# A hybrid decoder layer: sample states and half of the late weights by casting transfers from GpSimd, and the fourth tile's gate and ple one step later

### What does this kernel compute?

```python
h = rms_norm(x, norm_pre); z = h @ w_in              # 1024 -> 3584 = 7 blocks of 512
su, sv, sg, rq, rk, rv, rg = split(z)                # su, sv through gelu
a_out = silu(sg) * (su * (tril(w_s) @ layer_norm(sv) + b_s))
# retention, chunks of 128:
#   scores = (q k^T) * decay; o = scores @ v + w_q * (q @ s_prev)
#   s = gamma^c * s_prev + k^T @ (w_kv * v)
b_out = silu(rg) * group_norm(o)
x = x + rms_norm(concat(a_out, b_out) @ w_out, norm_post)
x = x + sigmoid(x @ w_ple_gate) * (p @ w_ple_proj)   # "gate" and "ple"
```

### What does the change do?

- The 16 sample states no longer go through f32 buffers and casts on ScalarE and GpSimd. GpSimd issues 16 transfers that cast to bf16 on the way, eight in each of steps 5 and 6, into 16 buffers that are all held at once. SyncE loads only the f32 copies for the updates.
- The sample step has the order of an ordinary one: one transpose group for q and k, the 64 small matmuls in two blocks of 32 instead of eight pieces, the masks for the update (VM, KM) made by VectorE after vx and not before scm. The separate q7/k7 transposes and the 8 casts of ScalarE go.
- w_out rows 0 to 511 (k 0 to 3) and all of w_gate come by six casting transfers of 1 MB (f32) from GpSimd. w_out rows 512 to 1023 keep staging and casts. 12 staged loads and their casts (6 each on ScalarE and VectorE) go. The xT tile of position 4 is loaded right after the staged w_out chunks.
- gate(3) and ple(3), with their tanh, product and add, move from the order of position 4 into step 5, where the other steps have theirs.
- The scratch for the descriptors of transfers from GpSimd goes from 1024 to 4096.

```diff
-PLAIN_NAMES = [("wout", k) for k in range(8)] + [("wgate", k) for k in range(8)] + [("wple", k) for k in range(2)] + ["wsTs"]
+PLAIN_NAMES = [("wout", k) for k in range(4, 8)] + [("wple", k) for k in range(2)] + ["wsTs"]
 SLOT_OF = {n: i % NSTG for i, n in enumerate(STG_NAMES)}
-SLOT_OF.update({n: (len(STG_NAMES) + 2 + i) % 5 for i, n in enumerate(PLAIN_NAMES)})
+SLOT_OF.update({n: (1 + i) % 4 for i, n in enumerate(PLAIN_NAMES)})
 SLOT_LIST = [[n for n in STG_NAMES + PLAIN_NAMES if SLOT_OF[n] == i] for i in range(NSTG)]
 SLOT_USE = {n: j + 1 for names in SLOT_LIST for j, n in enumerate(names)}
 W_AT = {(nb, c): 4 * i + c + 1 for i, nb in enumerate(W_BLOCKS) for c in range(4)}
-PLAIN_AT = {n: 29 + (i // 2) for i, n in enumerate(PLAIN_NAMES[:18])}
+PLAIN_AT = {n: 29 + (i // 2) for i, n in enumerate(PLAIN_NAMES[:6])}
 XT_USE0 = len(SLOT_LIST[4]) - 3
+assert SLOT_LIST[4][-1][0] == "w"
...
-        S0b = [stb[:, 3072 + i * 512:3584 + i * 512] for i in range(4)]
+        S0B_AT = [11, 12, 13, 14, 15, 2, 3, 4, 5, None, 0, 1, 6, 7, 8, 9]
+        S0b = [SUB[2][:].bitcast(BF16)[:, 0:512] if j is None else stb[:, j * 512:(j + 1) * 512] for j in S0B_AT]
+        S0F_SI = {16: 7, 17: 9, 18: 10, 20: 12}
...
                 if pos == 4:
-                    e.wait_ge(dve_s["wsTs"], 1)
+                    e.wait_ge(wd, W_AT[SLOT_LIST[4][-1][1:]])
+                    e.wait_ge(wa, W_AT[SLOT_LIST[4][-1][1:]])
...
             def state_load(f):
...
                 i = f % 5
-                if f == 0:
-                    e.wait_ge(wd, 37)
-                    e.wait_ge(wa, 37)
-                if f == 3:
+                if f in S0F_SI:
+                    e.wait_ge(pe_s["si"], S0F_SI[f])
+                if f == 19:
                     e.wait_ge(dve_s["mixa"], 4)
-                if 5 <= f < 21:
-                    b = f - 5
-                    e.wait_ge(act_s["s0a"] if b % 2 == 0 else pool_s["s0p"], b // 2 + 1)
                 if f >= 21:
                     e.wait_ge(d_ss[i], 16 * len([b for b in range(f - 20) if (16 + b) % 5 == i]))
-                if f < 16:
-                    src = st_in[f].rearrange("h d e -> d h e")
-                else:
-                    gi, h = (f - 16) // 4, f % 4
-                    src = st_in[4 * gi:4 * gi + 4, h].rearrange("b d e -> d b e")
+                gi, h = (f - 16) // 4, f % 4
+                src = st_in[4 * gi:4 * gi + 4, h].rearrange("b d e -> d b e")
                 e.dma_start(out=h4(S0f[i]), in_=src).then_inc(d_st[i], 16)
...
-            for k in range(8):
+            for k in range(4, 8):
                 plain(("wout", k), w_out_v[:, k, :])
+            xT_load(4)
             e.dma_start(out=gpost[:], in_=gvec_d[:, 0:1024]).then_inc(d_c["ld_gpost"], 16)
-            for k in range(8):
-                plain(("wgate", k), w_gate_v[:, k, :])
             p_load(0)
             for k in range(2):
                 plain(("wple", k), w_ple_v[:, k, :])
             p_load(1)
             plain("wsTs", wsTs_d.rearrange("p g n -> p (g n)"))
             p_load(2)
-            xT_load(4)
             p_load(3)
...
-                if pos == SPOS - 1:
-                    for f in range(5):
-                        state_load(f)
-                if pos == SPOS:
-                    for f in range(5, 9):
-                        state_load(f)
                 if pos > SPOS:
                     for b in range(3 * (pos - SPOS - 1), min(16, 3 * (pos - SPOS - 1) + 1)):
                         state_store(b)
-                if pos > 5:
-                    y_store(u - 1)
+                y_store(u - 1)
                 if pos == SPOS:
-                    for f in range(9, 20):
+                    for f in range(16, 20):
                         state_load(f)
...
             def s_inter(b):
                 if b == 0:
                     e.wait_ge(dve_s["ot"], SPOS)
-                    e.wait_ge(act_s["qk7"], 1)
-                e.wait_ge(act_s["s0a"] if b % 2 == 0 else pool_s["s0p"], b // 2 + 1)
+                    e.wait_ge(act_s["qk"], SPOS + 1)
+                e.wait_ge(d_sb[b // 4], 64)
                 o4 = h4(gb(4))
                 for h in range(4):
-                    r = e.matmul(out=o4[:, h, 8 * b:8 * b + 8], lhsT=S0b[b % 4][:, h * 128:(h + 1) * 128], rhs=QK[sl(SPOS)][:, h, 8 * b:8 * b + 8],
+                    r = e.matmul(out=o4[:, h, 8 * b:8 * b + 8], lhsT=S0b[b][:, h * 128:(h + 1) * 128], rhs=QK[sl(SPOS)][:, h, 8 * b:8 * b + 8],
...
             ple(2)
             e.wait_ge(act_s["x1"], 4)
             qktr(4)
+            z(4, SV)
+            z(4, SU)
             e.wait_ge(dve_s["th"], 2)
-            gate(3)
-            z(4, SV)
-            e.wait_ge(act_s["th"], 4)
-            ple(3)
-            z(4, SU)
-            e.wait_ge(dve_s["th"], 4)
+            e.wait_ge(dve_s["d"], 4)
             scores(4)
...
                 sgu(u)
-                if pos > 5:
-                    e.wait_ge(act_s["dump"], u)
-                    e.wait_ge(dve_s["d"], u)
-                    gate(u - 1)
-                if pos == SPOS:
-                    q7tr()
+                if pos == 5:
+                    e.wait_ge(dve_s["th"], 3)
+                e.wait_ge(act_s["dump"], u)
+                e.wait_ge(dve_s["d"], u)
+                gate(u - 1)
                 z(pos, ZK)
-                if pos > 5:
-                    e.wait_ge(dve_s["mixa"], u + 1)
-                    e.wait_ge(dve_s["S"], prompt_tiles(u))
-                    ple(u - 1)
-                fill(pos, 2, 1)
-                if pos > 5:
-                    e.wait_ge(act_s["x1"], u)
-                    if pos == SPOS:
-                        e.wait_ge(act_s["qk7"], 1)
-                    mixtr(u)
-                z(pos, ZV)
+                e.wait_ge(dve_s["mixa"], u + 1)
+                e.wait_ge(dve_s["S"], prompt_tiles(u))
+                ple(u - 1)
+                fill(pos, 0, 1)
+                e.wait_ge(act_s["x1"], u)
                 if pos == 5:
                     e.wait_ge(act_s["qk"], 5)
-                    mixtr(u)
-                fill(pos, 2, 1)
-                if pos == 5:
-                    e.wait_ge(dve_s["th"], 3)
-                else:
-                    e.wait_ge(act_s["th"], u)
+                mixtr(u)
+                z(pos, ZV)
+                fill(pos, 0, 1)
+                e.wait_ge(act_s["th"], u)
                 out_half(u, 0)
                 e.wait_ge(act_s["mx"], u + 1)
-                if pos == SPOS:
-                    k7tr()
-                else:
-                    qktr(pos)
+                qktr(pos)
                 out_half(u, 1)
-                fill(pos, 3, 1)
+                fill(pos, 0, 1)
                 z(pos, SV)
-                fill(pos, 2)
-                if pos == 5:
-                    e.wait_ge(dve_s["mixa"], 5)
-                else:
-                    e.wait_ge(dve_s["th"], u)
+                e.wait_ge(dve_s["th"], u)
                 scores(pos)
+                fill(pos, 8)
                 z(pos, SU)
-                fill(pos, 2)
                 if pos != SPOS:
-                    if pos == 5:
-                        e.wait_ge(dve_s["S"], 5)
                     uu(pos)
                     e.wait_ge(dve_s["ot"], u + 1)
                     if pos > SPOS:
                         e.wait_ge(dve_s["s1"], 16 - len(upd))
                     oo(pos)
+                fill(pos, 8)
                 z(pos, RG)
-                fill(pos, 2)
-                fill(pos, 4)
                 if pos == SPOS:
                     s_out()
...
             def s0(b):
-                e.wait_ge(d_st[b % 5], 16 * (b // 5 + 1))
-                if b >= 4:
-                    e.wait_ge(pe_s["si"], b - 3)
-                e.tensor_copy(out=S0b[b % 4], in_=S0f[b % 5]).then_inc(pool_s["s0p"], 1)
+                if b == 0:
+                    e.wait_ge(dve_s["wd"], 31)
+                    e.wait_ge(act_s["wa"], 31)
+                if b == 9:
+                    e.wait_ge(dve_s["mixa"], 3)
+                e.dma_start(out=h4(S0b[b]), in_=st_in[b].rearrange("h d e -> d h e")).then_inc(d_sb[b // 4], 16)
...
             vh(1)
+            wout_load(0)
             vh(2)
             gnr(0)
+            wout_load(1)
             vh(3)
             gnr(1)
             mixb(0)
             gnr(2)
+            wgate_load(0)
             mixb(1)
             gnr(3)
+            wgate_load(1)
             sgm(0)
             mixb(2)
             sgm(1)
+            wgate_load(2)
             mixb(3)
             sgm(2)
+            wgate_load(3)
...
+            def s0s(pos, n):
+                if pos in (SPOS - 2, SPOS - 1):
+                    for _ in range(n):
+                        s0(states.pop(0))
+
             for pos in range(5, NCH):
                 u = pos - 1
                 mixb(u)
                 qr(pos)
-                if pos == SPOS:
-                    s0(1)
                 kr(pos)
```

(104 more changed lines are left out.)

28 lines of the change are left out of this document (2 added, 26 removed).

### What does the profiler show before the change?

One profiled execution on the slowest core, in us unless ns is written; L12 is line 12 of the kernel. 1 busy time (PEld: TensorE's weight loads), 2 busy tenths in 40 slices (PEclk: granted clock), 3 DMA queues, 4 the chain that ended last, 5 costly groups with the idle time before them and its releaser, 6 DMA issues.

```text
span 461.5 us, 8545 instructions; the slowest of 8 cores (455.3 to 461.5 us)
## 1 busy us (share of the span) xinstructions
PE 412.2 (89%) x2484; PEld 205.1 (44%) x2484; DVE 299.4 (65%) x613; ACT 239.6 (52%) x321; POOL 217.8 (47%) x305
## 2 busy tenths in 40 slices
PE   2888879797889699976999999999999999999975
PEld 1434444343334355533445454545455545454432
DVE  1397778777527294935476768576868575756845
ACT  3547657765154364643526464645555656464532
POOL 1394157521525555553362737363636363726520
PEclk9999999999899899989599999999999999999999
DMA  7999995993274443228716262626270503020102
GB/s 209 326 309 309 305 308 172 277 314 115 103 227 116 128 112 102 60 69 212 245 34 207 81 197 95 191 90 190 108 229 1 170 2 105 0 92 1 70 0 92
DMA packets 49372, 68.94 MB, mean 149 GB/s; under 512 B 3376, under 2 KB 33072, under 8 KB 49328
## 3 DMA queue, kind: packets, MB, share of 16 engines
q1 hardware_dynamic: 49328, 68.40, 47.4%
HBM read 54.75 MB, written 13.63 MB: 148 GB/s over the span
## 4 chain that ended last, share of the span: by engine, by line
PE 66%; DMA 13%; issue 6%; ACT 5%; DVE 5%; POOL 4%; SPq 1%; DVEq 0%; ACTq 0%; POOLq 0%
PE ps_z L535 33%; PE ps_g L618 11%; DMA s_stage<-w_in 8%; PE ps_g L633 8%; PE ps_g L642 2%; DMA s_stage<-st 2%; PE ps_t L624 1%; DMA s_x<-x 1%; PE ps_g L517 1%; PE ps_g L678 1%; PE ps_z L915 1%; POOL s_stat L1697 1%; DMA s_xst<-xT 1%; PE ps_g L600 1%; DMA yp<-s_x 1%
## 5 line engine op out<-in xcount | busy, mean ns | idle before, releaser
L535 PE MATMUL ps_z<-s_win,s_xt 128*128 128x512 bf16 x952 | 230.7, 389 | 12.8 <-ACT s_win L962 3.9
L535 PEld LDWEIGHTS ps_z<-s_win,s_xt 128*128 128x128 bf16 x952 | 90.7, 99 | 119.1 <-issue 29.0
L618 PE MATMUL ps_g<-s_wout,s_xt 128*128 128x512 bf16 x256 | 61.3, 386 | 3.5 <-ACT s_xt L1039 2.7
L633 PE MATMUL ps_g<-s_wgate,s_xt 128*128 128x512 bf16 x240 | 54.2, 379 | 0.8 <-DVE s_ba L1383 0.7
L1276 DVE TENSOR_TENSOR s_tmp<-ps_z,s_rope 128x512 f32<-128x512 f32 x34 | 23.4, 689 | 33.3 <-PE ps_z L535 33.2
L618 PEld LDWEIGHTS ps_g<-s_wout,s_xt 128*128 128x128 bf16 x256 | 24.1, 99 | 30.9 <-issue 6.0
L1678 POOL TENSOR_SCALAR s_stat<-s_stat 128x1 f32<-128x1 f32 x17 | 9.4, 551 | 55.6 <-DVE s_stat L1287 55.6
L1055 ACT ACTIVATE s_ba<-ps_g 128x1024 f32<-128x1024 f32 x16 | 16.4, 1024 | 34.8 <-PE ps_g L633 33.6
L1316 DVE TENSOR_TENSOR s_sc<-ps_g,s_dd 128x512 bf16<-128x512 f32 x16 | 11.0, 689 | 35.7 <-PE ps_g L568 35.6
L633 PEld LDWEIGHTS ps_g<-s_wgate,s_xt 128*128 128x128 bf16 x240 | 22.6, 97 | 25.9 <-issue 1.0
L1039 ACT ACTIVATE s_xt<-ps_t 128x1024 bf16<-128x1024 bf16 x17 | 17.4, 1023 | 31.2 <-PE ps_t L609 31.2
(11 more groups left out here) (155 smaller groups left out, 688.3 us busy)
## 6 DMA issues: line engine op xcount, KB each, us to landing
s_x<-x SPq DMA_DIRECT2D x17, 512.0 KB, 5.6
s_stage<-w_in SPq DMA_DIRECT2D x17, 512.0 KB, 11.6
yp<-s_x SPq DMA_DIRECT2D x15, 512.0 KB, 3.2
s_xst<-xT SPq DMA_DIRECT2D x13, 512.0 KB, 5.4
s_stage<-st SPq DMA_DIRECT2D x20, 256.0 KB, 5.7
s_ba<-w_in SPq DMA_DIRECT2D x7, 512.0 KB, 11.3
s_stage<-w_out SPq DMA_DIRECT2D x7, 512.0 KB, 6.0
s_stage<-w_gate SPq DMA_DIRECT2D x6, 512.0 KB, 8.6
```

The source lines that it names most:

```text
L535: m = e.matmul(out=zb(pos, nb), lhsT=A[sl(pos)][:, k, :], rhs=win[:, k, nb * 512:(nb + 1) * 512], start=(k == 0), stop=(k == 7))
L618: m = e.matmul(out=gb(og(pos) + n), lhsT=A[sl(pos)][:, k, :], rhs=wout[:, k, n * 512:(n + 1) * 512], start=(k == 0), stop=(k == 7))
L633: m = e.matmul(out=gb(og(pos) + n), lhsT=A[sl(pos)][:, k, :], rhs=wgate[:, k, n * 512:(n + 1) * 512], start=(k == 0), stop=(k == 7))
```

### How long did it take before?

| | |
|---|---|
| time, median of 3 runs | 462.61 us (461.39 to 462.8) |
| the profiled execution: time, span of its slowest core (core 7) | 463.05 us, 461.5 us |
| spans of the cores | 455.3 to 461.5 us |
| PE busy | 412.2 us (89%) |
| DVE, ACT, POOL busy | 299.4, 239.6, 217.8 us (65, 52, 47%) |
| DMA queue of SyncE | 68.40 MB, 47.4% of 16 engines |
| chain that ended last | PE 66%, DMA 13%, issue 6%, ACT 5%, DVE 5%, POOL 4% |

### What was predicted before the run?

TensorE was taken as the limit over most of the kernel, the change acting in two stretches where it isn't. Terms 3 + 4 + 11 - 4 = 14 us gained gave 448.5 us, range 440 to 458 us.

### What happened to the run time?

New time over old: 0.9669, so faster.

The kernel took 446.84 us (median of 4 runs, 446.41 to 448.09), beside 462.71 us for the kernel before on the same chip (4 runs): a ratio of 0.9669 with a 95% interval of 0.9642 to 0.9696. The prediction was 448.5 us. The first block is the page of the changed kernel, cut to five lines; its slowest core is now core 4.

What follows compares the result with a forecast made beforehand.

Steps and rivals of the forecast that it cites:

- four terms: Whole kernel: gains of 3, 4 and 11 us, less 4 us for GpSimd's issues and weight transfers, 14 us in all.
- The sample step: First ZQ matmul to the next position's: from 38.87 us to about 28 us, a gain of 11 us.
- the reason given for it: Sample step: with all states cast and resident ahead, copies leave ScalarE and GpSimd and their waits go; 11 us gained.
- The xT load: Entry into the steps: loading position 4's xT tile earlier, with fewer casts ahead, gains 3 of 4.2 us.
- gate(3) and ple(3) into step 5: Removes the tanh wait, puts about 4.5 us of matmuls before mixtr(4): gains 4 of 4.3 us idle.
- What GpSimd's issues take: Steps 5 and 6: sixteen state transfers at an assumed 1 us per issue lose some 1.5 us each, 3 us together.
- the 3 us at which the kernel would have come out slower: Steps 5 and 6: at 3 us per issue each stretches 13 us, kernel about 471 us; chance of slower 0.08.
- The microsecond for weight transfers against the last w_in chunks: Weight transfers competing with the last w_in chunks: perhaps 1 us lost.

### Why was the prediction right, and which of its steps was not?

The main cause of the measured gain is the sample step, and in it two waits of TensorE that went away: one for the rotated q, which the kernel before asked for too early, and one behind the states' way through transfers, copies and four buffers. From the first matmul of its ZQ group to that of the next position it took 34.5 us before (median of the eight cores, 38.8 us on the slowest) and 25.1 us after, on every core. The prediction had 448.5 us, the kernel took 446.84 us. That its total came so near is in part luck: the errors of its four terms partly cancelled.

- **The sample step: 11 us forecast, 9.4 us in the median core and 13.7 us on the slowest. The step that failed is the reason given for it.** The prediction said that with the states cast and resident ahead, the copies would leave ScalarE and GpSimd and their waits would go. That is half of it in the median core. In the kernel before, with only the transposes of q and k put together at their ordinary place, the step fell from 34.5 to 29.8 us, 4.7 us; the rest, down to the 24.7 us of the changed kernel with its 64 small matmuls in pieces and its masks made early, is the states' way, 5.1 us. (Taken in the other order, with the early q transposes kept, the states' way gave 4.1 us, from 34.5 to 30.4 us: three issues of state transfers then stood ahead of q on GpSimd, and TensorE waited 4.39 us for it.) Before, TensorE stood 2.02 us for q, which GpSimd could not give earlier, and then ran at the lower clock. On the slowest core, whose 38.87 us the prediction had started from, the timeline gives the q transposes 3.5 us and the waits and slow spans of the states' way 9.3 us. The prediction had read the length of the step and not its waits.
- **Within the states' way it was the waits, not the work.** Sixteen copies that nobody waits for, added to the changed kernel, left it at 446.96 us. Leaving only the transfers out of the kernel before shortened the step by 2.1 us and left the kernel at 460.3 to 462.0 us, beside 460.6 and 462.3 us with them. So the rest is put down to the chain of transfer, copy, ring of four buffers and matmul with ScalarE's evictions behind it; the share of each link beyond those 2.1 us was not isolated.
- **The xT load: 3 us forecast, 5.1 us measured** (16.2 to 11.1 us from gate(0) to ZK(4), median of the cores; 4.4 us on the core that the prediction had read, where it took 3 of 4.2 us and all of it went). With the load put back behind the last staged weight the kernel took 451.4 us and that stretch 15.8 us. But the early place has to be paid for: with all weights staged again, in four slots, and the load still early, TensorE came to gate(0) 5.3 us later and the kernel took 452.55 us. The casting transfers did not save time themselves: with them and the late load TensorE came to ZK(4) at 121.5 us, and at 121.6 us in the kernel before. They freed the slot and the queue that let the load go first.
- **gate(3) and ple(3) into step 5: 4 us forecast.** Against the kernel before, ZK(4) to ZQ(6) fell by 1.4 us (46.8 to 45.4 us); with the move alone taken back from the changed kernel that stretch took 48.1 us, 2.7 us more, and the kernel 450.3 us. (With the early xT load and without the move mixtr(4) waited 5.13 us, where it waited 2.20 us before: part of what the load gives is lost there unless the gate fills it.) The term was too large since the moved matmuls had been filling a wait. The chain of waits of the changed kernel, with start, length and piece:

```profile
116.59 1.23 DVE s_x L1323
...
117.88 3.14 DMA yp<-s_x
...
121.08 5.13 DMA s_x<-x
...
126.30 1.16 ACT s_qk L937 x2
...
129.11 0.70 ACT s_vb L948
...
129.94 3.57 PE ps_z L527 x8
```

  The result of tile 0 is added, stored, its buffer is loaded with tile 4, and only then are the squares taken that scale z(4). The same chain stood in the kernel before, from 121.49 to 134.19 us, but gate(3) covered most of it; now TensorE waits 3.41 us and then spans 3.57 us for eight matmuls.
- **What GpSimd's issues take: 3 us forecast for two steps, 0.7 us measured in step 6** (22.6 to 23.3 us). Every kernel here with GpSimd's state transfers spread as in the changed one took 23.3 us there, every one without them 22.6 us; step 5 holds the moved gate too and shows no price of its own. An issue took about 0.8 us, not 1 (and not the 3 us at which the kernel would have come out slower), as the POOL timeline of the changed kernel shows between the group norm's power and mixb(5); mixtr(5) then waited 0.61 us.

```profile
165.21 1.62 POOL L1628 DMA_DIRECT2D s_stage<-st  x2
166.83 1.30 POOL L1601 TENSOR_TENSOR s_su<-s_su,s_tmp 128x512 f32<-128x512 f32 x1
168.04 0.81 POOL L1628 DMA_DIRECT2D s_stage<-st  x1
```

- **The microsecond for weight transfers against the last w_in chunks did not show** (start to gate(0): 105.4 us before, 104.9 us after), and a loss that was not forecast did: step 8 took 24.9 instead of 23.4 us. VectorE made the masks VM and KM after vx, ahead of the group norm's statistics of the sample tile. The DVE timeline of the changed kernel shows the first of the masks and then the statistics, 3.75 us later:

```profile
210.30 1.50 DVE L1484 TENSOR_SCALAR s_stage<-s_vh,s_cf 128x512 bf16<-128x512 bf16 x4
...
214.05 0.89 DVE L1259 BATCH_NORM_STATS2 s_stat<-ps_g 128x6 f32<-128x128 f32 x4
```

  In step 8 TensorE then waited 1.46 us for VectorE. With the masks back ahead of the scores' mask (scm), the small matmuls in pieces and q and k together, step 8 took 23.5 us and the kernel 444.87 us.

Put beside each other, in us gained: forecast 3 (xT), 4 (move), 11 (sample) and minus 4 (GpSimd and weight transfers), 14 in all; by the medians of the cores 5.1, 1.4, 9.4 and minus 0.7, with 0.5 ahead of gate(0) and minus 1.5 in step 8, 14.2 in all. The metric fell by 15.9 us, as the slowest core before had a sample step 4.3 us longer than the median core's.

### What carries over to other kernels?

Before a long step is put down to the work that it holds, list the waits of the engine that sets its end, and try each apart in both kernels: here two changes of about equal worth sat in one edit, and the visible work, sixteen copies, cost nothing as long as it waited for nothing. An operation that is asked for earlier than its input can be there stops an in-order engine; here TensorE's granted clock then fell to 0.50 on top of the 2.02 us. Before matmuls are moved out of a stretch, look at what ends the idle time that they cover.

### What did the runs show of the hardware?

- An issue of a casting transfer took GpSimd 0.75 to 0.97 us, whether it carried one state (about 0.8 us) or 1 MB of f32 weights (0.76 to 0.97 us). The Trainium skill, "DMA: Bandwidth & Descriptors", Anatomy of one DMA, calls the making of descriptors small and variable and says that many can be emitted before the cost of more shows. That the two sizes cost the same agrees; the next point shows where it ended here.
- With five state transfers issued in a row in each of steps 5 and 6, ahead of the layer norm, the kernel took 458.8 us. Four issues followed each other in 3.06 us, and the fifth stood 7.01 us (5.78 us in the step before; 2.9 to 7.0 us over the eight cores). It began each time 0.35 to 0.39 us after the transfer issued four before it had landed. That is not a plain limit of four in flight: the fourth of the five started while up to five earlier transfers had not landed. No run here shows what part the scratch of 4096 has in it.
- State transfers that write bf16 landed in 5.4 us in the median, but in 3.1 to 9.6 us on one core, with what else was moving; those of the kernel before, which write f32, in 5.7 us. The traffic beside them differed, so this is no price of the cast.
- Waits of 2.0 to 4.4 us before a group of matmuls were followed by spans of 3.3 to 3.6 us for eight matmuls instead of 1.89 us, and behind two waits in a row (2.53 and 1.76 us) the next eight took 3.62 us as well. So a wait of 2 us could cost 3.5 us. It did not always: after 2.08 us ahead of ple(3) in the kernel before, the next eight matmuls spanned 1.89 us at a granted clock of 1.00.
